# Rotary split into two halves, and both halves of the retention state in SBUF at once, in an eight-core decoder layer

### What is the reference?

```python
q = rotary(q.reshape(B, T, RET_HEADS, RET_DIM), pos)
k = rotary(k.reshape(B, T, RET_HEADS, RET_DIM), pos) * (RET_DIM ** -0.5)
# rotary: concat([x1*cos - x2*sin, x1*sin + x2*cos])
# retention, for each chunk:
scores = einsum('blhd,bmhd->bhlm', qc, kc) * dmask
inner = einsum('bhlm,bmhd->blhd', scores, vc)
cross = einsum('blhd,bhde->blhe', qc, s) * q_dec
s_new = s * chunk_dec + einsum('blhd,blhe->bhde', kc * k_dec, vc)
# then group norm of (inner + cross), times silu(g)
```

### Which lines change?

`rotary` is split: `rotary_pre` holds the ScalarE copy to `raw` and the cosine product, `rotary_post` the permutation, the sine product and the sum. For the second head of a pair, k's `pre` stays and its `post` goes behind a memory block; q's `pre` goes ahead of the transposes of the second head, a memory block and the first projection of g, and its `post` stays where the whole rotary was. In `stage3` the two halves of the state get a buffer each, `ssf2[:, 0]` and `ssf2[:, 1]`, in the place of `ssf` and `sso`; both loads are issued at the head of the stage, the copy of the first half to `ssb` moves behind the other ScalarE work of the stage, and the updated state is written over the loaded one and stored from there.

```diff
--- before.py
+++ after.py
@@ -388,9 +388,8 @@
         enda = rx_off[0]
         rx_off[0] = un0
         SH = 8
-        ssf = rx(SH * 128).rearrange("p (s e) -> p s e", s=SH)
+        ssf2 = rx(2 * SH * 128).rearrange("p (a s e) -> p a s e", a=2, s=SH)
         ssb = rx(SH * 128, BF16).rearrange("p (s e) -> p s e", s=SH)
-        sso = rx(SH * 128).rearrange("p (s e) -> p s e", s=SH)
         Sprev = rx(2 * 8 * 128, BF16).rearrange("p (a c e) -> p a c e", a=2, c=8)
         Stmp = rx(2 * 128).rearrange("p (a e) -> p a e", a=2)
         qdall = rx(TP, BF16)
@@ -474,19 +473,28 @@
         def pkeys(banks, tbs):
             return [("ps", b) for b in banks[:len(tbs)]]
 
-        def rotary(banks, tbs, tab, scale, dst, dkey):
+        def rotary_pre(banks, tbs, tab, scale):
             ntok = tbs[-1][0] + tbs[-1][1]
             pv = pview(banks, ntok)
             pk = pkeys(banks, tbs)
             act(lambda e: e.activation(out=raw[:, 0:ntok], in_=pv, func=AF.Copy), pk, ["raw"])
             dve(lambda e: e.scalar_tensor_tensor(out=t1[:, 0:ntok], in0=pv, scalar=scale, in1=tab[:, 0, 0:ntok],
                                                  op0=ALU.mult, op1=ALU.mult), pk + ["rot"], ["t1"])
+
+        def rotary_post(banks, tbs, tab, scale, dst, dkey):
+            ntok = tbs[-1][0] + tbs[-1][1]
+            pv = pview(banks, ntok)
+            pk = pkeys(banks, tbs)
             pe([("m", psf(b, n), permb[:], raw[:, t0:t0 + n], True, True) for (t0, n), b in zip(tbs, banks)],
                ["raw", "permb"], pk)
             dve(lambda e: e.scalar_tensor_tensor(out=t2[:, 0:ntok], in0=pv, scalar=scale, in1=tab[:, 1, 0:ntok],
                                                  op0=ALU.mult, op1=ALU.mult), pk + ["rot"], ["t2"])
             dve(lambda e: e.tensor_tensor(out=dst[:, 0:ntok], in0=t1[:, 0:ntok], in1=t2[:, 0:ntok], op=ALU.add),
                 ["t1", "t2"], [("rotout", dkey)])
+
+        def rotary(banks, tbs, tab, scale, dst, dkey):
+            rotary_pre(banks, tbs, tab, scale)
+            rotary_post(banks, tbs, tab, scale, dst, dkey)
 
         P.phase(1)
         P.dma("sp", rot[:, :, 0:TP], c_rotp, writes=["rot"])
@@ -610,8 +618,8 @@
             oall = oo[:, c, :]
             qk = [("rotout", ("q", c))]
             kk = [("rotout", ("k", c))]
-            P.dma("sp", ssf, sret[0:SH, h].rearrange("s d e -> d s e"), writes=["ssf"])
-            act(lambda e: e.activation(out=ssb.rearrange("p s e -> p (s e)"), in_=ssf.rearrange("p s e -> p (s e)"), func=AF.Copy), ["ssf"], ["ssb"])
+            for hf in range(2):
+                P.dma("sp", ssf2[:, hf], sret[SH * hf:SH * hf + SH, h].rearrange("s d e -> d s e"), writes=[("ssf", hf)])
             pb = psb(3)
             pe([("t", pb[:, 0:128], kT[:, c, TP:T], identb[:])], kk + ["identb"], [("ps", 3)])
             act(lambda e, pb=pb: e.activation(out=ktkd, in_=pb[:, 0:128], func=AF.Copy, scale=rmd[:, h, NSEQ:NSEQ + 1]),
@@ -644,20 +652,20 @@
             g8 = math.exp(8.0 * LG[h])
             for hf in range(2):
                 s0 = SH * hf
-                if hf == 1:
-                    P.dma("sp", ssf, sret[s0:s0 + SH, h].rearrange("s d e -> d s e"), writes=["ssf"])
-                    act(lambda e: e.activation(out=ssb.rearrange("p s e -> p (s e)"), in_=ssf.rearrange("p s e -> p (s e)"), func=AF.Copy), ["ssf"], ["ssb"])
+                ssf = ssf2[:, hf]
+                act(lambda e, ssf=ssf: e.activation(out=ssb.rearrange("p s e -> p (s e)"), in_=ssf.rearrange("p s e -> p (s e)"), func=AF.Copy),
+                    [("ssf", hf)], ["ssb"])
                 pe([("m", psf(5, 8, 8 * (s0 + s_)), ssb[:, s_, :], qds_[:, 8 * (s0 + s_):8 * (s0 + s_) + 8], True, True) for s_ in range(SH)],
                    ["ssb", "qds"], [("ps", 5)])
                 for q4 in range(2):
                     b = 2 + q4
                     sq0 = s0 + 4 * q4
                     pe([("m", psf(b), ktkd, vexp[:, sq0:sq0 + 4, :].rearrange("p s e -> p (s e)"), True, True)], ["ktkd", "vexp"], [("ps", b)])
-                    dve(lambda e, b=b, q4=q4: e.scalar_tensor_tensor(
-                        out=sso[:, 4 * q4:4 * q4 + 4, :].rearrange("p s e -> p (s e)"),
+                    dve(lambda e, b=b, q4=q4, ssf=ssf: e.scalar_tensor_tensor(
+                        out=ssf[:, 4 * q4:4 * q4 + 4, :].rearrange("p s e -> p (s e)"),
                         in0=ssf[:, 4 * q4:4 * q4 + 4, :].rearrange("p s e -> p (s e)"), scalar=g8, in1=psf(b),
-                        op0=ALU.mult, op1=ALU.add), [("ps", b), "ssf"], [("sso", q4)])
-                P.dma("sp", srs[s0:s0 + SH, h].rearrange("s d e -> d s e"), sso, reads=[("sso", 0), ("sso", 1)], track_out=True)
+                        op0=ALU.mult, op1=ALU.add), [("ps", b), ("ssf", hf)], [("ssf", hf)])
+                P.dma("sp", srs[s0:s0 + SH, h].rearrange("s d e -> d s e"), ssf, reads=[("ssf", hf)], track_out=True)
             dve(lambda e: e.tensor_tensor(out=oall[:, TP:T], in0=psf(5, 128), in1=inn, op=ALU.add), [("ps", 5), "inn"], [("oall", c, 1), ("xl2", 0)])
             osq_, okeys = gn_bufs(c)
             dve(lambda e: e.tensor_tensor(out=osq_, in0=oall, in1=oall, op=ALU.mult), [("oall", c, 0), ("oall", c, 1)], okeys)
@@ -750,19 +758,22 @@
             slot, sk = wslot(W["v"][hp])
             proj_v(slot, sk)
             slot, sk = wslot(W["k"][hp])
+            KS = 128.0 ** -0.5
             proj_b(slot, sk, 0, hT, [], TB, XB_)
             proj_b(slot, sk, 1, hT, [], TB, YB_)
-            rotary(XB_, TB, rot, 128.0 ** -0.5, kT[:, 0, :], ("k", 0))
-            rotary(YB_, TB, rot, 128.0 ** -0.5, kT[:, 1, :], ("k", 1))
+            rotary(XB_, TB, rot, KS, kT[:, 0, :], ("k", 0))
+            rotary_pre(YB_, TB, rot, KS)
             if hp == 0:
                 norm_mem()
             memkv_block(*W["mkv"][4 * hp + 0])
+            rotary_post(YB_, TB, rot, KS, kT[:, 1, :], ("k", 1))
             slot, sk = wslot(W["q"][hp])
             stage1_t(0, 2 * hp)
             proj_b(slot, sk, 0, hT, [], TB, XB_)
             stage1_a(0, 2 * hp)
             proj_b(slot, sk, 1, hT, [], TB, YB_)
             rotary(XB_, TB, rot, 1.0, qT[:, 0, :], ("q", 0))
+            rotary_pre(YB_, TB, rot, 1.0)
             stage1_t(1, 2 * hp + 1)
             memkv_block(*W["mkv"][4 * hp + 1])
             slot_g, sk_g = wslot(W["g"][hp])
@@ -770,7 +781,7 @@
             pv_ = pview(XB_, T)
             act(lambda e, pv_=pv_: e.activation(out=sgT[:, 0, :], in_=pv_, func=AF.Silu), pkeys(XB_, TB), [("sgT", 0)])
             stage1_a(1, 2 * hp + 1)
-            rotary(YB_, TB, rot, 1.0, qT[:, 1, :], ("q", 1))
+            rotary_post(YB_, TB, rot, 1.0, qT[:, 1, :], ("q", 1))
             proj_b(slot_g, sk_g, 1, hT, [], TB, YB_)
             pv_ = pview(YB_, T)
             act(lambda e, pv_=pv_: e.activation(out=sgT[:, 1, :], in_=pv_, func=AF.Silu), pkeys(YB_, TB), [("sgT", 1)])
```

### What did one profiled run look like?

How to read it: one execution, slowest core, us unless ns; L and a number is a source line. 1 busy time by engine, 2 the same in 40 slices (tenths; PEclk the granted TensorE clock), 3 DMA queues, 4 the chain that set the end, 5 groups by cost and what they waited for, 6 DMA issues and landing times.

```text
span 3359.1 us, 38195 instructions; the slowest of 8 cores (3331.6 to 3359.1 us)
## 1 busy us (share of the span) xinstructions
PE 2513.1 (75%) x15473; PEld 1328.6 (40%) x15473; DVE 939.9 (28%) x1254; ACT 539.4 (16%) x902; POOL 182.3 (5%) x188
## 2 busy tenths in 40 slices
PE   1666465857675778878854559699999999999995
PEld 1454333444442334334423334344444444444442
DVE  1323023232333222131022331412333223332235
ACT  2222022122221000022243330300000000000002
POOL 0000000000000000000001000000000000000000
PEclk9886777979797888898966769999999999999998
DMA  7343945545554332634208874153444444344443
GB/s 153 88 73 66 149 71 91 74 91 74 94 74 84 51 42 35 163 51 63 38 0 136 140 127 76 26 76 51 70 57 63 63 57 69 51 63 63 63 63 125
DMA packets 314373, 257.43 MB, mean 77 GB/s; under 512 B 5430, under 2 KB 289430, under 8 KB 309208
## 3 DMA queue, kind: packets, MB, share of 16 engines
q0 software_dynamic: 268416, 190.92, 41.2%
q1 hardware_dynamic: 45784, 64.07, 6.0%
HBM read 425.29 MB, written 20.59 MB: 133 GB/s over the span
## 4 chain that ended last, share of the span: by engine, by line
PE 66%; DVE 12%; DMA 10%; issue 6%; ACT 6%; DVEq 0%; SPq 0%; POOL 0%; ACTq 0%; POOLq 0%
PE PS L267 63%; DVE RX L1081 4%; DMA RH<-ck 3%; PE PS L269 3%; DMA RX<-sret 2%; DMA SL<-w_mix_out 1%; ACT oo L434 1%; DMA SL<-w_in 1%; DVE oo L436 1%; DVE RX L832 1%; ACT RH L950 1%; DVE RX L486 1%; DVE RX L482 0%; DMA yp<-RH 0%; DMA RX<-xprev 0%
## 5 line engine op out<-in xcount | busy, mean ns | idle before, releaser
L267 PE MATMUL PS<-RH,SL 128*128 128x512 bf16 (+1 forms) x7296 | 1226.4, 332 | 28.5 <-DVE RX L815 15.7
L267 PEld LDWEIGHTS PS<-RH,SL 128*128 128x128 bf16 x7296 | 623.2, 99 | 626.5 <-issue 72.1
L267 PE MATMUL PS<-SL,RA 128*128 128x512 bf16 (+1 forms) x3760 | 770.8, 360 | 100.6 <-DVE RX L1081 32.2
L267 PEld LDWEIGHTS PS<-SL,RA 128*128 128x128 bf16 x3760 | 356.2, 100 | 509.9 <-issue 253.3
L1081 DVE TENSOR_TENSOR RX<-RX,PS 128x512 f32<-128x512 f32 x396 | 271.6, 687 | 167.4 <-PE PS L267 166.4
L1073 DVE TENSOR_TENSOR RA<-RA,PS 128x512 bf16<-128x512 f32 x132 | 65.2, 549 | 633.9 <-PE PS L267 633.9
L1068 ACT ACTIVATE RA<-PS 128x512 f32<-128x512 f32 x132 | 55.2, 490 | 1030.8 <-PE PS L267 1030.8
L269 PE MATMUL PS<-identb,oo 128*128 128x128 bf16 (+1 forms) x688 | 57.9, 248 | 196.9 <-ACT oo L434 92.0
L269 PEld LDWEIGHTS PS<-identb,oo 128*128 128x128 bf16 (+1 forms) x688 | 50.1, 118 | 213.6 <-issue 213.6
L267 PE MATMUL PS<-RX 128*128 128x128 bf16 (+2 forms) x496 | 50.9, 260 | 110.0 <-ACT RX L649 72.0
L267 PE MATMUL PS<-RA,SL 128*128 128x512 bf16 (+2 forms) x768 | 100.4, 284 | 33.6 <-DMA SL<-w_in 31.0
(11 more groups left out here) (141 smaller groups left out, 1337.6 us busy)
## 6 DMA issues: line engine op xcount, KB each, us to landing
SL<-w_in POOLq DMA_DIRECT2D x44, 1024.0 KB, 11.4
SL<-w_gate POOLq DMA_DIRECT2D x22, 1024.0 KB, 9.4
SL<-w_up POOLq DMA_DIRECT2D x22, 1024.0 KB, 9.4
SL<-w_down POOLq DMA_DIRECT2D x22, 1024.0 KB, 8.1
RX<-xp SPq DMA_DIRECT2D x16, 1024.0 KB, 7.4
RH<-ck POOLq DMA_DIRECT2D x16, 1024.0 KB, 15.6
RH<-cv POOLq DMA_DIRECT2D x16, 1024.0 KB, 10.4
RX<-xprev SPq DMA_DIRECT2D x8, 1024.0 KB, 6.1
```

The costliest lines, as they stand in the source:

```text
L267: ins = e.matmul(m[1], m[2], m[3], start=m[4], stop=m[5])
```

### How fast was the old version?

| | |
|---|---|
| median of 3 timed runs | 3604.62 us (3359.43 to 3635.31) |
| the profiled execution | 3360.64 us, span 3359.1 us on its slowest core |
| spans of the 8 cores | 3331.6 to 3359.1 us, granted TensorE clock 0.879 to 0.884 |
| busy: PE, VectorE, ScalarE | 75%, 28%, 16% of the span |
| head pairs, 455 to 1073 us | PE busy 412.8 of 618 us, granted clock 0.81 to 0.83 |
| DMA of the core | 257.43 MB, mean 77 GB/s |

### What was predicted before the run?

TensorE, idle about a third of the head-pair passes, was taken to bound them. State 54, k's rotary 14, q's rotary 15 and faster matmuls 10 us sum to 93 us: 3360.6 to 3267 us, 8 in 10 between 3235 and 3303.

### What happened to the run time?

The kernel now needs 2.6% less time.

| | before | after |
|---|---|---|
| median of the timed runs | 3379.39 us (10 runs) | 3278.74 us (8 runs) |
| ratio after to before | | 0.974, 95% interval 0.9705 to 0.9775 |
| span of the slowest core, profiled | 3359.1 us | 3274.8 us |
| head pairs, median of 8 cores | 705.0 us | 624.5 us |
| in it: TensorE busy | 468.0 us | 459.5 us |

The medians hold some disturbed executions, and the ratio leaves them out. The three lower rows are worked out from the traces: on each core the stretch from the issue of the load of `c_rot` to that of `sconv`, which holds the four passes over the head pairs and nothing else, then the median over the cores. It became 80.5 us shorter. What stands ahead of it and behind it did not change: its start lies at 366.2 and 366.5 us, and what follows it takes 2276.5 and 2274.3 us (medians).

A forecast was written before the change was run, and what follows sets the result against it.

The forecast's parts named there:

- the state's part: State load in stage3: TensorE's eight waits for the ScalarE copy shrink from 9.0 to about 2.3 us each, 54 us.
- the faster matmuls: Head pairs: with fewer long waits, matmuls after them run faster (48 had taken 9.81 instead of 7.96 us), perhaps 10 us.
- The risk named with it: Second head's state loads, held by stores, land late: half the state term lost, about 3305 us; within 2%: 0.15.
- The rotary of k: Second head of a pair: a memory block fills TensorE's 4.54 us wait for the cosine product, three times, 14 us.
- The rotary of q: Second head, before the last projection: ScalarE copy, cosine product and permutation leave the wait, about 3.8 us x 4 = 15 us.

### Why was the prediction right?

The forecast was 3267 us, 93 us less than before, by three waits of TensorE in the head pairs; the slowest core's span fell by 84.3 us, from 3359.1 to 3274.8 us, and the ratio of the runs is 0.974 (interval 0.9705 to 0.9775).

**The main cause.** TensorE's waits in the head pairs fell from 223.5 to 150.6 us and its busy time from 468.0 to 459.5 us (medians of the cores), and the head pairs became 80.5 us shorter. Most of the gain is that the second half of the sample states is now on its way before it is needed. Before, its load could be issued only when the first half had been used, and TensorE stood 72.0 us in eight waits for the copy behind that transfer; after, 24.0 us in the waits for both copies. With the state's part of the change alone, the head pairs took 657.5 us instead of 705.0; with everything else changed but this one load issued late again, they took 690.3 us instead of 624.5. So the moment at which that load is issued is worth 65.8 us there. Some of this only makes good what moving the first copy late costs: the kernel with the late load was 14.3 us slower than one with the split rotary and the old stage (676.0 us), so that on top of the split rotary the state's part as a whole is worth 51.5 us. The second buffer only permits the early load: in the kernel with the late load it was there and nothing came of it.

**The sum.** The state's part was forecast at 54 us and gave 47.5 us alone; the rotary and the faster matmuls were forecast at 39 us together and gave 29.0 us alone. Each of the two groups was too large, and the time still fell well inside the stated range.

**The state, forecast at 54 us: right in mechanism, a little too large.** The waits for the copies fell from 72.0 to 24.0 us, 48.0 us, and the part alone gave 47.5 us. The forecast left 2.3 us of waiting per head. The first copy, now late in ScalarE's order, costs TensorE 2.3 us by itself, and the second one 0.42 us on top, which the forecast had not counted; with late landings as in the next point it is 3.0 us for each of the eight heads.

**The risk named with it, that loads of a second head are held back by the store of the same buffer: it hardly came about.** On the slowest core a copy waits for its load once, in the second head of the second pair. The timeline of that core in the changed kernel (start, busy us, [idle before]; SPq is SyncE's queue, L656 the copy of either half, `srs` the stored and `sret` the loaded state), and below it what that queue itself waited for from 450 to 990 us (total us, times, longest us):

```profile
658.64 2.10 SPq L133 DMA_DIRECT2D srs<-RX  x2
...
664.43 2.06 SPq L133 DMA_DIRECT2D RX<-sret  x2
...
677.54 1.06 ACT L656 ACTIVATE RX<-RX 128x1024 bf16<-128x1024 f32 x1 [3.52 <-DMA RX<-sret]
678.74 1.23 PE L267 MATMUL PS<-RX 128*128 128x8 bf16 x10 [3.35 <-ACT RX L656]
```

```profile
SPq L175 <- DMA srs<-RX: 4.9, 4, 2.0
```

The stores held the queue for at most 2.0 us at a time, 4.9 us in all four pairs, 1.8 us of it in this one. The copy waited 3.52 us because one of its two loads took 11.2 us to land, where 5.5 us is the median; in the first pair the store held the queue for 2.0 us and no copy waited. What delayed the landing stays open. Six of the eight cores show one such wait, of 1.2 to 4.4 us, and two none. The forecast of 3305 us for this risk, half of the state's term lost and no faster matmuls, was far from coming. The place of the waits agrees with what the Trainium skill states in "DMA: Bandwidth & Descriptors", section "Anatomy of one DMA — SWDGE (gpsimd) path": DMA engines do not wait on semaphores, and a DMA's semaphore wait happens on the issuing sequencer before dispatch. In this trace the waits for the stores are those of SyncE's own queue, as in the row above, and the two loads stand in its order behind the stores of the head before and behind the store of a memory block.

**The rotary of k, forecast at 14 us.** The wait of 4.5 us for the cosine product is gone in the three pairs where it was counted. There was a fourth one, ahead of the window in which the waits were read: from 370 us on, the kernel before shows 50.1 us in 8 waits and not 45.5 in 7. It gave little: in the first pair the memory tokens are normalised right behind it, and TensorE's wait for that grew from 13.9 to 17.3 us (medians; 13.8 us with the state's part alone, 18.9 us with the rotary's part alone). The forecast came out right here by luck: the window was too short by one wait, and that wait was nearly worthless.

**The rotary of q, forecast at 15 us.** The 8.0 and the 1.6 us of waiting, with a permutation of 1.12 us between them, became one wait of 6.3 us and a permutation of 0.65 us ahead of it. That is 3.7 us a pair, where 3.8 us had been forecast: the sine product is still behind eight steps of the state recurrence on VectorE, and the projection needs its banks.

**The faster matmuls, forecast at 10 us beside the others: half wrong.** TensorE's busy time in the head pairs fell by 8.5 us. But with the state's part alone it fell by 0.6 us and with the rotary's part alone by 8.4 us, and that part as a whole, waits and busy time, gave 29.0 us, just what its waits had been forecast at. TensorE's waits fell there by only 21.5 us: besides the wait for the memory tokens, that for the copy of the transposed keys grew, from 5.6 to 7.9 us, since q's copy to `raw` now stands ahead of it in ScalarE's order, and 2.2 us more were lost in a wait ahead of all that was changed. So the faster matmuls made good what the rotary gained less in waiting, and the removed state waits brought none. Also its row was ill chosen: the 48 matmuls behind q's rotary took 9.81 us before and still 9.48 us after, since they still come after 6.3 us of idling; the granted clock of their first 3.6 us after is 0.57. The gain is elsewhere: the 32 matmuls of the memory block behind k's rotary went from 4.88 to 3.66 us, and the permutations of second heads from 1.12 to 0.65 us. The row before, behind a permutation that had waited 4.54 us:

```profile
938.83 4.88 PE L267 MATMUL PS<-SL,RA 128*128 128x256 bf16 x32
```

Right behind that wait, from 937.9 to 939.0 us, the granted clock was 0.50, the level of 1.2 GHz; k's permutation in the changed kernel, right behind a memory block, had 1.00, the level of 2.4 GHz. The Trainium skill states in "TensorE: Matmul & The Clock Gate", section "The HAM clock gate (the "warmup" mystery)", that the array runs at half clock after idling; the 0.50 right behind the wait and the 1.00 without one agree with that.

### What carries over to other kernels?

When an engine waits for a transfer, look at what issues it: the load of the next piece belongs ahead of the work on this piece in the issuing queue, and a second buffer is only the permission for it. Before crediting a removed wait, ask what else ends at the same place: a wait that another long chain covers gives little (k's rotary in the first pair), and one that is replaced by an engine's remaining queue gives only the difference (q's rotary, 3.7 of 10.7 us). A copy that waits for a transfer holds all that stands behind it on its engine. With the copy of the first half put back at the head of the stage, ScalarE stood up to 17.2 us for one transfer, and the kernel's time could not be told from that of the changed kernel.

### What was not expected of the hardware?

How long one and the same load takes to land varied more than the forecast allowed for. Over all cores, 512 KB of state took 4.0 to 11.7 us with both halves issued together (medians of the cores 5.5 to 5.9 us), against 3.8 to 7.4 us one at a time before (4.6 to 5.2 us), with blocks of 1 MB of weights being loaded in the same stage. With both halves issued together and the copy of the first half put back at the head of the stage, ScalarE stood 23.7 to 35.4 us by core for these loads. Which other transfer delayed the slow ones was not separated, nor was what this spread costs in time.
